# Second-key codes masked into the row products' bank, and turned one-hots made from codes

## The chip, the core and the metric

One NeuronCore of a Trainium2 chip runs the whole layer as one program. Its engines work from queues of their own and wait for each other by semaphores: PE (TensorE, matrix products; PEld is its weight loads), DVE (VectorE), ACT (ScalarE), POOL (GpSimd) and SP (SyncE, which here only issues DMAs). The metric is the device time of the program in microseconds (us), the median of the runs.

## The reference, cut to what matters

The layer ends in a PEER feed-forward block over 256 tokens. Each token has 8 heads; each head picks 16 experts out of 128 x 128, so 128 experts a token, each named by a first key (0 to 127) and a second key (0 to 127):

```python
top, pos = lax.top_k(cand, PEER_TOPK)
eidx = jnp.take_along_axis(cidx, pos, axis=-1)      # i1 * 128 + i2
gate = jax.nn.softmax(top, axis=-1)
...
u = jnp.take(expert_u, idx, axis=0)
act = jax.nn.gelu(jnp.einsum('td,tkd->tk', h_t, u), approximate=False)
vv = jnp.take(expert_v, idx, axis=0)
return jnp.einsum('tk,tkd->td', g * act, vv)
```

The kernel takes 896 of the 2048 columns of `expert_u` and 1104 of `expert_v` as dense products of all experts with all tokens, and picks from them; the other columns it gathers expert by expert.

## The kernel before, in words

**Dense part, keys.** PE multiplies 128 tiles of `expert_u` (one for each first key j, line 1405) with the tokens; ACT stores each as `dense[:, b, j // 2, :, j % 2]` (line 916): partition = second key, and for a token a row of 128 first keys. Meanwhile DVE finds the experts (`route`), gathers of the other columns run on POOL (`gather`, line 628) and DVE multiplies and sums each gathered row with the tokens (`dots`, line 1883, 256 of them). 202 (`LATE`) of them are done ahead of the stage below.

**The picking stage** runs over q, 64 groups of four tokens. Its PE loop is at lines 1450 to 1460. For each q it issues, in this order:
- `spread_keys(q + 1)` (line 1389): one bf16 product of digit codes with a code table gives a bank of four 128 x 128 scores. ACT turns these into one-hots of the first key, `hot` (`one_hot`, line 896, Relu with a bias). The codes are 8 numbers an expert and lie in a tile of 128 partitions of which the rest is zero; SP loads one group's codes with each `code_tile` (line 497) from a DRAM scratch into which ACT wrote them (line 906).
- `key_rows(q)` (line 1417): four f32 products `hot` x `dense`, one a token, into bank 5 or 6: partition = one of the token's 128 experts, columns = 128 second keys.
- `turn_one_hot(q)` (line 1424): four f32 transposes of `hot` into bank 7; ACT copies the bank over the token's part of `dense` (`keep_turned`, line 925).
- from q = 37 on also `token_weights(q - 37)` (line 1447): four f32 products of weighted one-hots of the second key with the turned one-hots; ACT stores them (`keep_weights`, line 930). They are the weights of the last stage.

DVE in the same loop: `pick(q)` (line 1891) takes from each row of the bank the column of the second key: four instructions, each compare with `iota`, multiply and sum. Then, except where q stands in `NO_DOT`, one dot, and from q = 36 on `weigh(q - 36)`: weighted one-hots, of which DVE makes those tokens (line 1941) that `pool_tokens` doesn't give to POOL (line 670). PE and DVE are at most two groups apart (banks 5 and 6); there are three buffers of weighted one-hots.

The last 5 + 32 groups of `token_weights` follow after the loop. Then comes **the last stage**: 1536 products of the weights with the tiles of `expert_v` (line 1473), which SP loads in a ring of four (line 514), while POOL gathers the other columns and DVE sums them (line 1957).

An f32 product is two instructions in the trace (x8 for four products); a transpose is one.

Of the kernel before, what the change touches and what calls it, by code (L numbers as in the profile page):

```python
# [100 lines left out]
def build_layer(nc, x, cols, ada, w_in, w_tail, lora_up, keys,  # L101
                u_dense, u_rows, v_dense, v_rows, out, codes):
    with ExitStack() as ctx:
# [43 lines left out]
        h2T = hT  # L147
        colp = new(NCOL)
# [88 lines left out]
        code = [colp[:, 0:2 * P].bitcast(BF16), view(route_at + 8 * P, 2 * P).bitcast(BF16)]  # L237
        assert route_at + 10 * P <= take(0)
        eq = new(2 * TOPK, TOPK)
        iota, one_minus = new(P), new(1)  # L240
# [5 lines left out]
        digit_at = [take(0) - TB * KTOP, take(2 * KTOP)]  # L246
        digits = [view(a, 2 * KTOP).bitcast(BF16).rearrange("p (t k) -> p t k", t=4) for a in digit_at]
        code_w = [ones[:, n * KTOP // 2:(n + 1) * KTOP // 2].bitcast(BF16) for n in range(2)]
# [10 lines left out]
        kept_tile = [view(a, KU, P) for a in kept_at]  # L259
        gate, idx1f, idx2f = (view(front_at + n * TB * KTOP, TB, KTOP) for n in range(3))  # L260
# [9 lines left out]
        spare = ring_at + 2 * KU * P  # L270
        assert ring_at + VD <= spare and spare + 2 * P <= ring_at + SL
# [66 lines left out]
        digits_made, digits_saved = sem("first_key_digits_made"), sem("first_key_digits_saved")  # L338
        code_land = [sem(f"first_key_code_landed{n}") for n in range(4)]
        code_zero = sem("code_tile_zeroed")  # L340
# [47 lines left out]
        def _(sp):  # L388
# [99 lines left out]
            def code_tile(q):  # L488

                b, t = divmod(4 * q, P)  # L490
                if q == 0:
                    sp.wait_ge(code_zero, 2)
                    sp.wait_ge(digits_saved, 16 * TB)
                if q >= 4 and q % 2 == 0:
                    sp.wait_ge(spread, q - 2)
                rows = code[q // 2 % 2][4 * (q % 2):4 * (q % 2) + 4, :]
                sp.dma_start(rows.rearrange("r (t k) -> r t k", t=4), codes[b, t:t + 4].rearrange("t r k -> r t k")).then_inc(code_land[q % 4], 16)

            loaded = [j for j in range(NKEYS) if j not in KEPT]
            for n, j in enumerate(loaded):  # L500
                if n >= len(u_tile):
                    sp.wait_ge(tile_ps, loaded[n - len(u_tile)] + 1)
                    product_tile(j)
                if j == NKEYS - 5:
                    for q in range(4):
                        code_tile(q)

            for q in range(4, T // 4):
                code_tile(q)
# [18 lines left out]
        def _(pool):  # L528
# [114 lines left out]
            high, low, coded, part = (view(a, P) for a in (digit_at[0], digit_at[0] + P, digit_at[1], digit_at[1] + P))  # L643
            number(nc.gpsimd.iota(high, [[2, 8], [0, 16]], base=0, channel_multiplier=0, allow_small_or_imprecise_dtypes=True))
            number(nc.gpsimd.iota(low, [[0, 8], [2, 16]], base=0, channel_multiplier=0, allow_small_or_imprecise_dtypes=True))
            nc.gpsimd.memset(colp[:, 0:2 * P], 0.0).then_inc(code_zero, 1)
            for n in range(2):
                settled()
                number(nc.gpsimd.affine_select(out=coded, in_=high, compare_op=ALU.is_equal, fill=0.0, base=-4 * n, pattern=[[0, P]], channel_multiplier=1))
                number(nc.gpsimd.affine_select(out=part, in_=low, compare_op=ALU.is_equal, fill=0.0, base=-4 * n - 2, pattern=[[0, P]], channel_multiplier=1))  # L650
                settled()
                number(nc.gpsimd.tensor_tensor(coded, coded, part, ALU.add))
                for r in (1, 3):
                    settled()
                    number(nc.gpsimd.affine_select(out=coded, in_=coded, compare_op=ALU.not_equal, fill=-1.0, base=-4 * n - r, pattern=[[0, P]], channel_multiplier=1))
                settled()
                number(nc.gpsimd.tensor_copy(code_w[n], coded))
            assert made[0] == NUMBERS
            pool.wait_ge(w_used, WOUT + 16 + 5)
# [42 lines left out]
        def _(act):  # L702
# [188 lines left out]
            def one_hot(q):  # L891

                act.wait_ge(spread, q + 1)
                if q >= 2:
                    act.wait_ge(turned, q - 1)
                nc.scalar.activation(hot[q % 2].rearrange("p a b -> p (a b)"), bank(0), ACT.Relu, bias=one_minus).then_inc(hot_out, 1)

            for j in range(NKEYS):
                act.wait_ge(tile_ps, j + 1)
                if j == (junk_at - half_at[1]) // (2 * P) * 2:  # L900
                    act.wait_ge(u_dot, EARLY)
                if j == NKEYS - D // P:
                    act.wait_ge(picked, 8)
                    act.wait_ge(digits_made, TB)
                    for b in range(TB):
                        act.dma_start(codes[b], digits[b]).then_inc(digits_saved, 16)
# [15 lines left out]
            def keep_turned(q):  # L922

                act.wait_ge(turned, q + 1)
                nc.scalar.activation(by_token(q), bank(7).rearrange("p (t k e) -> p k t e", t=4, e=2), ACT.Copy).then_inc(turn_out, 1)
# [54 lines left out]
        def _(pe):  # L980
# [400 lines left out]
            pe.wait_ge(sc_out, 2 * 4)  # L1381
            def spread_keys(q):

                if q % 2 == 0:
                    for n in range(2):
# [22 lines left out]
            def key_rows(q):  # L1408
# [3 lines left out]
                else:  # L1412
                    pe.wait_ge(picked_out, 4 * (q - 1))
# [721 lines left out]
```

## Time and profile before

| | |
|---|---|
| median of 3 runs | 1918.75 us (1918.11 to 1919.34) |
| profiled execution: its time / its span | 1919.74 us / 1918.0 us |
| busy: PE, DVE, POOL, ACT | 95%, 69%, 40%, 18% of the span |
| HBM traffic | 317 GB/s over the span |

The busy shares are averages over stages with different limits, so they are read by stage: the end of the dense `expert_u` products is at 1223 us, the end of the picking loop at about 1378 us, the last stage starts at 1421.7 us and ends at 1909.7 us. What the engines wait for in a stage tells its limit. Granted TensorE clock over the span: 0.984 of full speed.

### The profile page before, as it was taken

Reading aid. Unit: us, or ns where it says so; the run is one execution under the profiler, and the core shown is the slowest. Engines: PE = TensorE matmul, PEld = TensorE weight load, DVE = VectorE, ACT = ScalarE, POOL = GpSimd, SP = SyncE. Lnnn points to the kernel's source line nnn. Section 1 sums busy time; section 2 is a strip of 40 time slices with the busy share of each in tenths; the row PEclk is TensorE's granted clock in tenths of the full one; section 3 lists DMA queues with packets and bytes.
Section 4 is the critical chain, followed back from the end, with each engine's and each line's share of the span. In section 5 each row is a group of like instructions: output and inputs, shape, how many; then the busy total and the mean of one; then the engine's idle time right before and its main releaser. Section 6 shows DMA issues by size and latency. Waiting matters only on the chain.

```text
span 1918.0 us, 28107 instructions
## 1 busy us (share of the span) xinstructions
PE 1826.6 (95%) x10734; PEld 1409.4 (73%) x10753; DVE 1322.7 (69%) x2642; ACT 347.2 (18%) x778; POOL 768.4 (40%) x786
## 2 busy tenths in 40 slices
PE   3899999999999999999999999989899999999997
PEld 3787788787885458888888888778876666656664
DVE  5855666666663333598999985799986666666666
ACT  3022222222222020011111111365530000000001
POOL 2002212222111000465444443338778865744573
PEclk8789999999999999999999999999999999999999
DMA  9956656765581963999999999877559999999996
GB/s 394 420 208 263 228 201 248 293 256 214 220 351 56 421 237 138 375 327 409 393 404 407 410 407 410 303 213 212 177 166 408 409 408 409 409 408 409 409 407 276
DMA packets 125948, 609.59 MB, mean 318 GB/s; under 512 B 16896, under 2 KB 17280, under 8 KB 102784
## 3 DMA queue, kind: packets, MB, share of 16 engines
q1 hardware_dynamic: 67776, 330.59, 44.3%
q0 software_dynamic: 57344, 274.76, 37.4%
q10 hardware_dynamic: 704, 2.52, 0.3%
q8 instruction: 86, 1.41, 0.3%
q14 instruction: 38, 0.31, 0.0%
HBM read 603.35 MB, written 4.46 MB: 317 GB/s over the span
## 4 chain that ended last, share of the span: by engine, by line
PE 78%; DMA 8%; DVE 7%; POOL 4%; issue 1%; ACT 1%; SPq 0%; DVEq 0%; ACTq 0%; POOLq 0%
PE ps L1473 22%; PE ps L1405 20%; PE ps L1053 15%; PE ps L1102 6%; PE ps L1293 6%; DMA arena<-in_v_dense 3%; POOL arena L670 3%; PE ps L1141 3%; DMA arena<-in_ada 2%; DVE arena L1534 2%; DVE ps L1891 2%; POOL arena L628 2%; DVE arena L1883 2%; PE ps L1447 1%; DMA arena<-in_w_in 1%
## 5 line engine op out<-in xcount | busy, mean ns | idle before, releaser
L1473 PE MATMUL ps<-arena 128*128 128x368 f32 x1536 | 477.4, 473 | 8.4 <-DMA arena<-in_v_dense 7.7
L1473 PEld LDWEIGHTS ps<-arena 128*128 128x128 f32 x1536 | 300.8, 196 | 183.6 <-DMA arena<-in_v_dense 11.4
L1957 DVE SCALAR_TENSOR_TENSOR arena<-arena 128x944 f32<-128x944 f32 x254 | 305.2, 1202 | 173.5 <-DMA arena<-in_v_rows,arena 170.3
L628 POOL DMA_INDIRECT arena<-in_u_rows,arena x256 | 259.2, 1012 | 333.7 <-DVE arena L1883 269.8
L1405 PE MATMUL ps<-arena 128*128 128x256 f32 x1792 | 387.4, 379 | 0.6 <-DMA arena<-in_u_dense 0.6
L628 POOL DMA_INDIRECT arena<-in_v_rows,arena x256 | 319.2, 1247 | 160.5 <-DVE arena L1957 117.1
L1405 PEld LDWEIGHTS ps<-arena 128*128 128x128 f32 x1792 | 340.3, 190 | 47.2 <-DMA arena<-in_u_dense 1.0
L1053 PE MATMUL ps<-arena 128*128 128x256 f32 x1440 | 348.3, 386 | 2.3 <-DMA arena<-in_w_in 2.3
L1883 DVE SCALAR_TENSOR_TENSOR arena<-arena,ps 128x1152 f32<-128x1152 f32 x208 | 277.4, 1350 | 47.2 <-DMA arena<-in_u_rows,arena 44.7
L1053 PEld LDWEIGHTS ps<-arena 128*128 128x128 f32 x1440 | 261.5, 190 | 40.6 <-DMA arena<-in_w_in 4.1
L1513 DVE SCALAR_TENSOR_TENSOR arena<-arena 128x2048 f32<-128x2048 f32 x60 | 143.6, 2393 | 29.7 <-DMA arena<-in_ada 29.2
L1102 PE MATMUL ps<-arena 128*128 128x512 f32 x256 | 115.2, 598 | 0.0
L916 ACT ACTIVATE arena<-ps 128x256 f32<-128x256 f32 x128 | 52.0, 406 | 329.9 <-PE ps L1405 302.9
L1293 PE MATMUL ps<-arena 128*128 128x256 f32 x512 | 111.4, 379 | 0.0
L1293 PEld LDWEIGHTS ps<-arena 128*128 128x128 f32 x512 | 96.9, 190 | 13.0
L601 POOL TENSOR_TENSOR arena<-arena 128x256 f32<-128x256 f32 x40 | 39.1, 978 | 130.5 <-PE ps L1141 94.8
L780 ACT ACTIVATE arena<-ps 128x256 f32<-128x256 f32 x152 | 55.5, 382 | 189.9 <-PE ps L1141 138.9
L1102 PEld LDWEIGHTS ps<-arena 128*128 128x128 f32 x256 | 46.9, 190 | 51.0 <-issue 49.9
L1534 DVE SCALAR_TENSOR_TENSOR arena<-arena 128x512 f32<-128x512 f32 x112 | 75.0, 746 | 10.3 <-DMA arena<-in_ada 10.2
L1657 DVE TENSOR_TENSOR arena<-ps,arena 128x256 f32<-128x256 f32 x40 | 17.0, 425 | 90.8 <-PE ps L1141 90.8
L1141 PEld LDWEIGHTS ps<-arena 64*64 64x64 f32 x2112 | 50.4, 133 | 39.6 <-issue 35.1
L1417 PE MATMUL ps<-arena 128*128 128x128 f32 x512 | 70.6, 279 | 9.0 <-DVE ps L1891 7.6
(270 smaller groups left out, 1752.1 us busy)
## 6 DMA issues: line engine op xcount, KB each, us to landing
arena<-in_ada SPq DMA_DIRECT2D x96, 1024.0 KB, 7.4
arena<-in_v_dense SPq DMA_DIRECT2D x128, 552.0 KB
arena<-in_u_dense SPq DMA_DIRECT2D x128, 448.0 KB, 11.5
arena<-in_w_in SPq DMA_DIRECT2D x45, 1024.0 KB, 7.3
arena<-in_w_tail SPq DMA_DIRECT2D x32, 1024.0 KB, 9.0
arena<-in_w_in SPq DMA_DIRECT2D x12, 512.0 KB, 16.5
arena<-in_u_rows,arena POOLq DMA_INDIRECT x256
arena<-in_v_rows,arena POOLq DMA_INDIRECT x256
```

Source lines behind the costliest of these rows:

```text
L628: nc.gpsimd.indirect_dma_start(out=row, out_offset=None, in_=table[:, :], in_offset=bass.IndirectOffsetOnAxis(ap=i32(idx[:, b, k:k + 1]), ...
L1053: last = mm(bank(b, 0, T), w[:, k, :], hT[:, k, :], start=(k == 0), stop=(k == KC - 1))
L1102: return mm(bank(OUT_BANKS[g][b]), yT[:, OUT_K[n], b * P:(b + 1) * P], w, start=(n == 0), stop=(n == KC - 1))
L1141: last = mm(out(w, a, q), l(HALVES[w], a, q), r(HALVES[w], a, q), start=True, stop=True)
L1293: last = mm(bank(b0 + s // 2, (s % 2) * T, (s % 2) * T + T), w[:, kk, s * P:(s + 1) * P], h2T[:, k, :], start=(k == 0 and s % 2 == 0), sto ...
L1405: last = mm(bank(5 + j % 2, 0, T), w[:, k, :], h2T[:, k, :], start=(k == 0), stop=(k == KU - 1))
L1417: last = mm(bank(5 + q % 2, i * P, (i + 1) * P), hot[q % 2][:, i, :], dense[:, b, :, t, :], start=True, stop=True)
L1473: last = mm(sums(b)[:, g, :], dense[:, b, j // 2, :, j % 2], w[:, g * VG:(g + 1) * VG], start=(j == 0), stop=(j == NKEYS - 1))
L1513: ins = stt(dst, ring[:, slot, :], silu_c[:, k:k + 1], dst, ALU.mult, ALU.add)
L1534: v0.done(stt(a, row, silu_c[:, k:k + 1], a, ALU.mult, ALU.add), name)
L1883: stt(row, row, 1.0, h, ALU.mult, ALU.mult, accum_out=actv[:, b, k:k + 1]).then_inc(u_dot, 1)
L1957: stt(total[b], row, w, total[b], ALU.mult, ALU.add).then_inc(v_sum, 1)
```

## The change: what it does

- Each expert has now four digits (two of each key), centred, and their squares: 8 rows x 4 tokens in 32 partitions, and a 33rd row of ones. A code tile holds four groups (`CG`), so that SP loads 16 tiles and not 64, in two buffers. A table has four variants, one for each token of a group; the 33rd row brings in what was ACT's bias.
- `spread_keys` becomes four bf16 products of 128 columns, one a token, over 33 partitions.
- `key_rows` begins with one bf16 product of 512 columns over 33 partitions, codes x `second_w` (scaled by 2^100): it puts 0 where a column is the expert's second key and a huge negative number elsewhere. The four f32 products are added on top of it in the same bank.
- `pick` becomes one maximum over 512 elements, four results.
- `turn_one_hot` becomes one bf16 product of 512 columns over 33 partitions, codes x `first_w`; ACT makes the one-hot from it while it copies (Relu with a bias, not Copy).
- POOL makes the tables ahead of its first gather (22 operations, many four times as wide, where there were 14), DVE makes 4 digits and not 2, and its bias is dropped. ACT writes the codes of the first 128 tokens at tile 64 and those of the others at tile 112 (both at 112 before).
- DVE waits, after 190 of the 202 early dots, for the codes to be saved, and then sets a row of ones on which SP's second code tile waits.
- `NO_DOT` skips other groups, and POOL makes one of four weighted one-hots in even groups up to q = 25 and two in odd ones (two in all before).

```diff
+        code = [view(a, 2 * KTOP).bitcast(BF16).rearrange("p (g k) -> p g k", g=CG) for a in code_at]
...
+        first_w, second_w = (view(a, 2 * P).bitcast(BF16).rearrange("p (t k) -> p t k", t=4) for a in table_at)
...
+            def code_tile(m):
+
+                b, t = divmod(m * 4 * CG, P)
+                if m == 0:
                     sp.wait_ge(digits_saved, 16 * TB)
+                if m < len(code):
+                    sp.wait_ge(code_one, m + 1)
+                else:
+                    sp.wait_ge(turned, CG * (m - 1))
+                sp.dma_start(code[m % len(code)][0:32], codes[b, t:t + 4 * CG].rearrange("(g t) r k -> (t r) g k", t=4)).then_inc(code_land[m % len(code)], 16)
...
                 if q >= 2:
-                    act.wait_ge(turned, q - 1)
-                nc.scalar.activation(hot[q % 2].rearrange("p a b -> p (a b)"), bank(0), ACT.Relu, bias=one_minus).then_inc(hot_out, 1)
+                    act.wait_ge(y_ps, q - 1)
+                nc.scalar.activation(hot[q % 2].rearrange("p a b -> p (a b)"), bank(0), ACT.Relu, bias=cst[:, 3:4]).then_inc(hot_out, 1)
...
+            def code_of(q):
+                return code[q // CG % len(code)][0:33, q % CG, :]
+
             def spread_keys(q):
 
-                if q % 2 == 0:
-                    for n in range(2):
-                        pe.wait_ge(code_land[(q + n) % 4], 16 * (q // 4 + 1))
+                if q % CG == 0:
+                    pe.wait_ge(code_land[q // CG % len(code)], 16 * (q // CG // len(code) + 1))
                 if q:
                     pe.wait_ge(hot_out, q)
-                mm(bank(0), code_w[q % 2], code[q // 2 % 2], start=True, stop=True).then_inc(spread, 1)
+                for i in range(4):
+                    last = mm(bank(0, i * P, (i + 1) * P), first_w[0:33, i, :], code_of(q), start=True, stop=True)
+                last.then_inc(spread, 1)
...
-                    pe.wait_ge(picked_out, 4 * (q - 1))
+                    pe.wait_ge(picked_out, q - 1)
+                mm(bank3(5 + q % 2, 4), code_of(q), second_w[0:33], start=True, stop=False)
                 pe.wait_ge(hot_out, q + 1)
                 for i in range(4):
                     b, t = divmod(4 * q + i, P)
-                    last = mm(bank(5 + q % 2, i * P, (i + 1) * P), hot[q % 2][:, i, :], dense[:, b, :, t, :], start=True, stop=True)
+                    last = mm(bank(5 + q % 2, i * P, (i + 1) * P), hot[q % 2][:, i, :], dense[:, b, :, t, :], start=False, stop=(i == 3))
                 last.then_inc(y_ps, 1)
...
-                for i in range(4):
-                    last = nc.tensor.transpose(bank(7, i * P, (i + 1) * P), hot[q % 2][:, i, :], ident)
-                last.then_inc(turned, 1)
+                mm(bank3(7, 4), code_of(q), first_w[0:33], start=True, stop=True).then_inc(turned, 1)
...
-                for i in range(4):
-                    t = 4 * q + i
-                    keyed = bank(5 + q % 2, i * P, (i + 1) * P)
-                    stt(keyed, iota, idx2T[:, t:t + 1], keyed, ALU.is_equal, ALU.mult, accum_out=val1T[:, t:t + 1]).then_inc(picked_out, 1)
+                V.tensor_reduce(val1T[:, 4 * q:4 * q + 4], bank3(5 + q % 2, 4), AX.X, ALU.max).then_inc(picked_out, 1)
...
-            V.memset(view(route_at + 8 * P, 2 * P), 0.0).then_inc(code_zero, 1)
-            dots(ndot[0], LATE)
+            V.memset(code[0][32:33], 1.0).then_inc(code_one, 1)
+            dots(ndot[0], LATE - 12)
+            dve.wait_ge(digits_saved, 16 * TB)
+            V.memset(code[1][32:33], 1.0).then_inc(code_one, 1)
+            dots(LATE - 12, LATE)
...
-NO_DOT = (0, 3, 6, 9, 12, 15, 18, 21, 24, 27)
+NO_DOT = (0, 4, 8, 12, 16, 20, 24, 28, 62, 63)
...
-    return (2, 3) if q < P // 4 - LAG - 1 else (3,) if q < P // 4 or q % 3 else ()
+    return (2, 3) if q < P // 4 - LAG - 1 and q % 2 else (3,) if q < P // 4 or q % 3 else ()
```

## Rows read from the trace of the kernel before

**Rows 1.** Busy by stage: window, length, PE, PEld, DVE, ACT, POOL, PEclk, DMA, GB/s

```profile
1223.40:1303.20 79.80, 65.27 (x485) 57.44 (x496) 77.40 (x362) 46.37 (x78) 27.63 (x31) 0.98 0.68 208
1303.20:1378.00 74.80, 68.89 (x537) 62.87 (x546) 74.80 (x314) 45.51 (x77) 63.84 (x73) 1.00 0.69 212
1378.00:1421.70 43.70, 37.96 (x307) 36.51 (x307) 39.88 (x138) 24.28 (x40) 30.26 (x32) 0.96 0.27 75
1421.70:1909.70 488.00, 479.90 (x1664) 303.04 (x1664) 310.49 (x259) 6.25 (x14) 310.75 (x249) 1.00 1.00 398
```

**Rows 2.** Chain of waits in the loop's first part: start us, us, what

```profile
1255.77 2.21 DVE ps L1891 x16
1257.98 1.22 DVE arena L1883 x2
1259.19 1.13 DVE ps L1891 x8
```

**Rows 3.** Timeline of one unhindered PE group: start us, us, engine, line, form, count

```profile
1225.92 0.60 PE L1424 MATMUL ps<-arena 128*128 128x128 f32 x4
1226.35 0.38 PE L1389 MATMUL ps<-arena 128*128 128x512 bf16 x1
1226.57 1.06 PE L1417 MATMUL ps<-arena 128*128 128x128 f32 x8
1227.46 0.60 PE L1424 MATMUL ps<-arena 128*128 128x128 f32 x4
```

**Rows 4.** Timeline of one group with token weights, in brackets idle time before

```profile
1321.24 1.35 DVE L1883 SCALAR_TENSOR_TENSOR arena<-arena,ps 128x1152 f32<-128x1152 f32 x1
1322.52 0.60 DVE L1941 TENSOR_SCALAR arena<-arena 128x128 f32<-128x128 f32 x2
1323.17 1.03 POOL L628 DMA_INDIRECT arena<-in_u_rows,arena  x1 [0.16 <-issue]
1323.19 0.97 PEld L1447 LDWEIGHTS ps<-arena 128*128 128x128 f32 x8 [0.40 <-POOL arena L670]
1324.24 1.63 POOL L670 TENSOR_SCALAR arena<-arena 128x128 f32<-128x128 f32 x2
1326.04 1.00 POOL L628 DMA_INDIRECT arena<-in_u_rows,arena  x1 [0.17 <-issue]
```

**Rows 5.** Timeline of DVE in `route`: a reduction of 512 elements

```profile
1116.46 0.68 DVE L1828 TENSOR_REDUCE arena<-arena 128x32 f32<-128x512 f32 x1
```

**Rows 6.** Timeline of PE earlier: products over 64 partitions between products over 128

```profile
316.34 0.59 PE L1245 MATMUL ps<-arena 128*128 128x256 f32 x2
316.87 0.18 PEld L1075 LDWEIGHTS ps<-arena 64*128 64x128 f32 x1 [0.33 <-issue]
316.87 0.48 PE L1075 MATMUL ps<-arena 64*128 64x256 f32 x1
317.19 0.38 PE L1075 MATMUL ps<-arena 64*128 64x256 f32 x1
317.50 0.70 PE L1081 MATMUL ps<-arena 128*128 128x256 f32 x2
```

**Rows 7.** Timeline of PE at the loop's end

```profile
1378.01 1.13 PE L1447 MATMUL ps<-arena 128*128 128x128 f32 x8 [0.66 <-issue]
1381.12 4.25 PE L1447 MATMUL ps<-arena 128*128 128x128 f32 x22 [1.71 <-issue]
```

**Rows 8.** Waits, 1223:1300 (us in total, times, longest); one in the timeline

```profile
PE ps L1435 <- DVE arena L1925: 2.3, 1, 2.3
1228.72 0.10 PEld L1389 LDWEIGHTS ps<-arena 128*128 128x128 bf16 x1 [0.90 <-DMA arena<-first_key_codes]
```

**Rows 9.** Timeline ahead of the stage: POOL's first gather, DVE's dot 190, SP's codes

```profile
768.38 1.17 POOL L628 DMA_INDIRECT arena<-in_u_rows,arena  x1 [36.12 <-DVE arena L1830]
1195.15 1.36 DVE L1883 SCALAR_TENSOR_TENSOR arena<-arena,ps 128x1152 f32<-128x1152 f32 x1 [1.05 <-DMA arena<-in_u_rows,arena]
1197.88 0.63 SPq L497 DMA_DIRECT2D arena<-first_key_codes  x2
```

More of the change, by code:

```diff
@@ L147, in build_layer @@
         h2T = hT
+        NCOL_AT = take(0)
         colp = new(NCOL)
@@ L245, in build_layer @@
         actv, wv = new(TB, KTOP), new(TB, KTOP)
-        digit_at = [take(0) - TB * KTOP, take(2 * KTOP)]
-        digits = [view(a, 2 * KTOP).bitcast(BF16).rearrange("p (t k) -> p t k", t=4) for a in digit_at]
-        code_w = [ones[:, n * KTOP // 2:(n + 1) * KTOP // 2].bitcast(BF16) for n in range(2)]
+        digit_at = take(2 * KTOP) - TB * KTOP
+        digits = view(digit_at, 4 * KTOP).bitcast(BF16).rearrange("p (d s k) -> p d s k", d=4, s=2)
+        code_at = [route_at + 8 * P, digit_at + TB * KTOP]
+        code = [view(a, 2 * KTOP).bitcast(BF16).rearrange("p (g k) -> p g k", g=CG) for a in code_at]
         assert take(0) <= ring_at + 3 * SL
@@ L337, in build_layer @@
         spread, hot_out = sem("first_keys_spread"), sem("one_hot_ready")
[L338 to L340 removed]
+        digits_made, digits_saved = sem("key_digits_made"), sem("key_digits_saved")
+        code_land = [sem(f"key_codes_landed{n}") for n in range(len(code))]
+        code_one = sem("code_row_of_ones")
         y_ps, picked_out = sem("key_rows_ready"), sem("products_picked")
@@ L504, in _ @@
                 if j == NKEYS - 5:
[L505 to L509, printed above, removed]
+                    for m in range(len(code)):
+                        code_tile(m)
+            for m in range(len(code), T // 4 // CG):
+                code_tile(m)
             for j in range(NKEYS, 2 * NKEYS):
@@ L901, in _ @@
                     act.wait_ge(u_dot, EARLY)
+                if j in (NKEYS // 2, NKEYS - D // P):
+                    b = j // (NKEYS - D // P)
+                    act.wait_ge(digits_made, b + 1)
+                    act.dma_start(codes[b], digits.rearrange("p d s k -> p (d s) k")).then_inc(digits_saved, 16)
                 if j == NKEYS - D // P:
                     act.wait_ge(picked, 8)
-                    act.wait_ge(digits_made, TB)
-                    for b in range(TB):
-                        act.dma_start(codes[b], digits[b]).then_inc(digits_saved, 16)
                     for c in range(2 * 4):
@@ L924, in keep_turned @@
                 act.wait_ge(turned, q + 1)
-                nc.scalar.activation(by_token(q), bank(7).rearrange("p (t k e) -> p k t e", t=4, e=2), ACT.Copy).then_inc(turn_out, 1)
+                nc.scalar.activation(by_token(q), bank(7).rearrange("p (t k e) -> p k t e", t=4, e=2), ACT.Relu, bias=cst[:, 3:4]).then_inc(turn_out, 1)
             def keep_weights(q):
@@ L1853, in make_digits @@
                 settle()
-                r(V.tensor_copy(hf, u32(hu)))
-                r(V.tensor_copy(lf, u32(lu)))
+                r(V.tensor_copy(part, u32(whole)))
                 settle()
-                r(V.tensor_copy(digits[b][:, 0, :], hf))
-                r(tt(digits[b][:, 1, :], hf, hf, ALU.mult))
-                r(V.tensor_copy(digits[b][:, 2, :], lf))
+                for n, middle in enumerate((3.5, 7.5)):
+                    half = part.rearrange("p (a n) k -> p n a k", n=2)[:, n, :, :]
+                    r(ts(half, half, middle, None, ALU.subtract))
@@ L1860, in make_digits @@
                 settle()
-                tt(digits[b][:, 3, :], lf, lf, ALU.mult).then_inc(digits_made, 1)
+                if b:
+                    dve.wait_ge(digits_saved, 16)
+                else:
+                    dve.wait_ge(numbers, NUMBERS)
+                r(V.tensor_copy(digits[:, :, 0, :], part))
+                tt(digits[:, :, 1, :], part, part, ALU.mult).then_inc(digits_made, 1)
             def gate_sums(b):
```

87 lines of the change are left out of this document (45 added, 42 removed).

## The prediction

> **What bounds the kernel now.** I read the busy times by stage first [rows 1]. The last stage, 488 us, has PE busy 479.9 us and the DMA engines at their full share: both are at their limit, the change touches neither, so whatever start it gets it takes as long. The picking loop ends at 1378 us, 43.7 us ahead of that start. So the change is decided between 1223.4 and 1378 us, and moves the end one for one. Of that stretch rows 1 has two parts: 79.8 us without token weights (37 groups, up to 1303.2 us) and 74.8 us with them (26 intervals between token products).
>
> In the first part DVE is busy 77.4 of 79.8 us, and the chain of waits runs through DVE alone [rows 2]: 2.21 + 1.22 + 1.13 us and a second 1.22 us are three groups, three picks and two dots, 1.93 us a group. PE could go faster: in a group in which nothing holds it, the turning takes 1226.35 - 1225.92 = 0.43 us, the spreading 0.22, the row products 0.89, together 1.54 us [rows 3]. In the second part DVE has no idle time at all [rows 1], and POOL none either: from one gather to the next 2.87 us, of which 1.63 us are two weighted one-hots [rows 4]. PE's weight loads wait 0.40 us for POOL [rows 4], so a PE group there is worth 2.87 - 0.40 = 2.47 us: 1.54 and 0.93 for the token products.
>
> **The change part by part.** *DVE and POOL.* Three picks and two dots in 5.78 us, a dot being 1.28 us (start to start, 1321.24 to 1322.52 [rows 4]), make a pick 1.07 us. The maximum has 512 elements; the only row with as many is 0.68 us [rows 5], from SBUF, not PSUM. I take 0.68 (bounds 0.6 to 0.8). Three groups of four with a dot: DVE needs 0.68 + 0.75 x 1.28 = 1.64 us a group in the first part, and with 2.5 of four weighted one-hots at 0.26 (two from 1322.52 to the next pick at 1323.03, a little less than the row's 0.60) 0.68 + 1.28 + 0.64 = 2.60 in the second. POOL, with one and two one-hots in turn, comes to 2.87 - 0.41 = 2.46. All of these bounds fall; what is late next is PE.
>
> *PE, its streams.* Row products 0.89 as before. The mask is 512 bf16 columns like the old spreading, 0.22; the turning becomes the same, 0.22, for 0.43. The spreading goes from one product of 512 columns to four of 128, each with its own weights. No such product is in the trace: 0.055 each if only the columns count (a quarter of 0.22), 0.11 if as slow as one 128-column transpose (0.43 / 4). I take 0.07, nearer the lower end, as a bf16 weight load lasts 0.10 us [rows 8] and an f32 one 0.18 [rows 6]; so 0.28. Together 0.89 + 0.22 + 0.22 + 0.28 = 1.61 us for 1.54: PE's own work doesn't shrink. The Trainium skill (TensorE: Matmul & The Clock Gate, Back-to-back issue gap) gives about 81 ns for a weight load with its 128-column product in a stream; by that the spreading would be 0.32 us and the sum below 2.5 us more.
>
> *PE, the change of form.* Now every code product runs over 33 partitions, the others over 128; before, all in this loop ran over 128 (the codes lay in a zeroed tile). The trace has no 33, but it has products over 64 amid products over 128 [rows 6]. There a 256-column product follows its like after 0.21 us (the second of line 1245 starts at 316.34 + 0.59 - 0.38 = 316.55). The first over 64 starts 0.32 after that, 0.11 late; it lasts 0.48 and not 0.38, because its weights are loaded in the open (load and product start together at 316.87): 0.10 more. Back again: 317.50 is 0.31 after 317.19, 0.10 late, and line 1081's first product costs 0.70 - 0.38 - 0.21 = 0.11 extra. A trip to the other form and back costs 0.42 us. Here the weights on the way in are bf16, so I take 0.36 (bounds: 0.2, if all weights are loaded under other work, and 0.42). By the order of the loop, turning, spreading and the next mask stand together: one trip a group in the first part. Token products stand between turning and spreading: two trips a group in the second. The Trainium skill (TensorEngine Tiling (Array Packing), Key Properties) says that a change of tiling mode drains the engine, and lists modes of 128, 64 and 32 rows; by it 33 rows run as 64 and drain. The row above carries the price, that sentence only the guess that 33 behaves like 64.
>
> So PE needs 1.61 + 0.36 = 1.97 us a group in the first part and 1.61 + 0.93 + 0.72 = 3.26 in the second, above DVE's 1.64 and 2.60 and POOL's 2.46.
>
> *Sum.* First part: 37 x 1.97 = 72.9, and what stays beside the groups: 2.3 us in which PE waits for the first 128 tokens' weights [rows 8] and about 0.7 for its two lone transposes. 75.9 for 79.8: 3.9 us less. Second part: 26 x 3.26 = 84.8 for 74.8: 10.0 more. End of the loop: token products 27 start 3.1 us after those of 26 [rows 7], 1.71 of it idle, because DVE still has a dot in groups 62 and 63; the new `NO_DOT` takes these away: 1.7 less. Net 4.4 us more: 1919.74 us of the profiled execution become 1924.1. That execution was 1.0 us above the median of the runs, so 1923.
>
> *Priced at nothing.* POOL's longer table making: it idles 36 us ahead of its first gather [rows 9]. Even with all 22 operations at four times today's length it ends inside that time; past it, gathers start later. DVE's two further digits, some 2 us (an estimate: eight operations of 512 and 256 elements by the 0.68 row, less the dropped bias): DVE has the slack to 1223 us, as its dots wait there for gathers (1.05 us before dot 190 [rows 9]). The new wait of DVE for the saved codes: ACT issues them at tile 112 as before, 16 tiles ahead of the loop; behind that wait stand 12 dots and the second row of ones, and for that waits SP, with the last four dense tiles in its queue. DVE passes at 1196.5, SP gets there at 1197.9 [rows 9]: 1.4 us of margin, then each us later is up to one us for PE. Code tiles in the loop: SP fetches after the last turning of a buffer, three groups ahead of the use, 5.9 us. In the trace PE once waits for codes, until 1228.7 [rows 8], that SP can ask for only after group 1's spreading, at the loop's start (1223.4): 5.3 us. It fits, barely. ACT's Relu for Copy adds about 0.1 us to two instructions that have time under 1.97.
>
> **The rivals.**
> *No price for the change of form.* 33 partitions may be run in the form of 128, or drain nothing. Then all three engines meet: 1.66 us a group by DVE and PE in the first part (64.4 us with the 3.0 beside, 15.4 less), 2.62 in the second (68.1, 6.7 less), and 1.7 at the end: 23.8 less, 1895. For it: no product of 33 in the trace. Against it: the row with 64 has its load in the open both ways.
> *Half the price.* Draining 0.2, weights loaded meanwhile: 0.16 x (37 + 52) = 14 us less than forecast, 1909. For it: weights are loaded ahead everywhere in this loop; against it: rows 6, where they aren't.
> *Narrow spreading.* The four weight loads of 128 columns don't hide under 128 bf16 columns. At 0.11 each, 0.15 x 63 = 9.6 us more: 1932. It is at 0.055 that the sum falls by 3.8 to 1919.
> *Codes late.* From 5.6 us of landing on, each us costs a us in each of nine tiles of the first part: 8 us would make 1944. Against it: after the first groups the DMA engines have a share of 0.68 [rows 1].
> That the change doesn't pick what it says has no time of its own.
>
> **How the numbers follow.** Forecast 1923 (its own range 1917 to 1929) 0.40; half the price 1903 to 1917, 0.17; no price 1890 to 1903, 0.18; narrow spreading 1929 to 1940, 0.20; codes late or the start held up 0.05. A measurement of this kernel can tell 0.2%, 3.8 us, from no change: faster is under 1914.9, slower above 1922.6. Faster: 0.18 and most of the half price, 0.30. Slower: just over half of the forecast, narrow spreading, late codes: 0.48. Same: 0.22. The range that leaves out 0.2: 1897 (half of the no-price case) to 1934 (two thirds of the narrow one).
>
> **What would show it.** In the profile after: DVE with idle time in both parts, waiting for the row products; PE's code products in a form of 33 rows, with an idle gap of its own ("issue") and weight loads in the open on both sides; groups of 1.97 and 3.26 us; the maximum at 0.68; the last stage at 488 us again. Wrong is the forecast if row products follow the mask at 0.22 without a gap (then 1895), if four spreading products take 0.44, or if PE waits for codes.

## The result and the profile after

The changed kernel takes 1924.49 us (median of 9 runs, 1921.09 to 1926.50), the kernel before 1918.68 us beside it (9 runs, 1917.01 to 1921.46): a ratio of 1.0024, 95% interval 1.0016 to 1.0032. It is slower, by just over what a measurement of this kernel can tell. Its profiled execution took 1921.23 us (span 1919.5), the second shortest of the nine, so the rows below show less of the difference than the medians do: 1.5 us of 5.8.

Busy times by stage of the changed kernel (window, its length, busy us and count for PE, PEld, DVE, ACT, POOL, then PEclk, DMA share, GB/s):

```profile
1225.50:1286.00 60.50, 60.50 (x459) 43.93 (x458) 52.10 (x87) 40.70 (x65) 21.55 (x23) 1.00 0.73 227
1286.00:1309.00 23.00, 21.57 (x113) 15.52 (x113) 16.57 (x32) 11.53 (x18) 11.54 (x13) 0.70 0.62 188
1309.00:1380.00 71.00, 71.00 (x515) 53.80 (x514) 60.30 (x127) 43.17 (x71) 46.99 (x53) 1.00 0.61 193
1423.60:1911.20 487.60, 480.23 (x1664) 303.05 (x1664) 310.36 (x259) 6.23 (x14) 316.55 (x249) 1.00 1.00 398
```

Against [rows 1] the roles have changed: PE shows no idle time in the first and third window, and DVE, which had none in the second part before, is busy 60.3 of 71 us. The last stage is 487.6 us for 488.0. The second window is new: its granted clock is 0.70, where the kernel before has 0.98 over its whole first part.

DVE in the loop (line, operation, shapes, count, busy us, mean ns, then the idle time before them and what ended it):

```profile
L1908 DVE TENSOR_REDUCE arena<-ps 128x4 f32<-128x512 f32 x63 | 43.4, 689 | 29.1 <-PE ps L1444 26.4 <-issue 2.6
```

The pick is 0.69 us, forecast 0.68, and DVE now waits for PE's row products. PE's timeline of one group of the first part (line 1450 is the turning, 1414 the spreading, 1440 the mask, 1444 the row products):

```profile
1248.72 0.39 PE L1450 MATMUL ps<-arena 33*128 33x512 bf16 x1
1248.95 0.38 PE L1414 MATMUL ps<-arena 33*128 33x128 bf16 x4
1249.17 0.38 PE L1440 MATMUL ps<-arena 33*128 33x512 bf16 x1
1249.48 1.16 PE L1444 MATMUL ps<-arena 128*128 128x128 f32 x8
1250.57 0.39 PE L1450 MATMUL ps<-arena 33*128 33x512 bf16 x1
```

From turning to turning it is 1.85 us. The four narrow products of the spreading take 1249.17 - 1248.95 = 0.22 us, 0.055 each. The row products start 0.31 us after the mask, where the other code products take 0.22: 0.09 late. They last until 1250.57, 1.09 us, where [rows 3] have 0.89. Their first weight load starts together with them, behind 0.26 us without a load:

```profile
1249.48 0.97 PEld L1444 LDWEIGHTS ps<-arena 128*128 128x128 f32 x8 [0.26 <-issue]
```

Both ends of the trip to another form are there, as in [rows 6]. In the second part it is made twice (line 1472 is the token products):

```profile
1327.76 0.39 PE L1450 MATMUL ps<-arena 33*128 33x512 bf16 x1
1328.07 1.16 PE L1472 MATMUL ps<-arena 128*128 128x128 f32 x8
1329.16 0.39 PE L1414 MATMUL ps<-arena 33*128 33x128 bf16 x4
1329.40 0.38 PE L1440 MATMUL ps<-arena 33*128 33x512 bf16 x1
1329.70 1.16 PE L1444 MATMUL ps<-arena 128*128 128x128 f32 x8
1330.80 0.39 PE L1450 MATMUL ps<-arena 33*128 33x512 bf16 x1
```

3.04 us a group, from turning to turning; there too PE waits for nobody. What the forecast didn't have is in the clock (busy times in short windows, PEclk third from the end):

```profile
1288.00:1292.00 4.00, 2.57 (x17) 1.52 (x17) 3.17 (x6) 2.81 (x6) 0.94 (x1) 1.00 0.86 288
1292.00:1296.00 4.00, 4.00 (x27) 3.07 (x27) 3.07 (x6) 1.95 (x3) 1.14 (x2) 0.77 0.21 77
1296.00:1300.00 4.00, 4.00 (x18) 2.76 (x17) 3.11 (x6) 1.26 (x2) 3.75 (x5) 0.50 0.50 147
1304.00:1308.00 4.00, 4.00 (x18) 3.17 (x18) 2.48 (x6) 0.69 (x1) 1.20 (x2) 0.53 0.60 182
```

From 1294 to 1308 us PE runs at the lower of its two levels (0.50, 1.2 GHz), and a group's row products take 2.0 us and not 1.09. Just before, PE stood still twice: 0.77 us behind ACT, which loaded a table for the GELU (1.28 us, from 1286.78) ahead of its one-hots, and 0.66 us for DVE's weights:

```profile
1289.02 0.40 PE L1414 MATMUL ps<-arena 33*128 33x128 bf16 x4 [0.77 <-ACT arena L917]
1291.70 0.33 PE L1460 MATMUL ps<-arena 128*128 128x128 f32 x1 [0.66 <-DVE arena L1943]
```

### The profile page after: what moved, and what is told of

It is laid out like the page before. It is cut to its first block, busy times and chain, and to the rows that moved or that the text cites. A ratio compares the mean times of both kernels' runs of the same rounds, so it can differ in the third digit from the quotient of the medians.

```text
span 1919.5 us, 27685 instructions
## 1 busy us (share of the span) xinstructions
PE 1844.6 (96%) x10817; PEld 1399.5 (73%) x10817; DVE 1299.5 (68%) x2204; ACT 352.8 (18%) x778; POOL 771.8 (40%) x780
## 4 chain that ended last, share of the span: by engine, by line
PE 85%; DMA 8%; DVE 3%; ACT 1%; issue 1%; POOL 1%; SPq 0%; DVEq 0%; ACTq 0%; POOLq 0%
PE ps L1498 22%; PE ps L1431 19%; PE ps L1075 15%; PE ps L1124 6%; PE ps L1315 6%; PE ps L1444 4%; DMA arena<-in_v_dense 3%; PE ps L1163 3%; PE ps L1472 3%; DMA arena<-in_ada 2%; DVE arena L1559 2%; DMA arena<-in_u_dense 1%; PE ps L1450 1%; DMA arena<-in_w_in 1%; PE ps L1414 1%
## 5 line engine op out<-in xcount | busy, mean ns | idle before, releaser
L1498 PEld LDWEIGHTS ps<-arena 128*128 128x128 f32 x1536 | 300.7, 196 | 183.3 <-DMA arena<-in_v_dense 11.4
L632 POOL DMA_INDIRECT arena<-in_v_rows,arena x256 | 324.9, 1269 | 154.2 <-DVE arena L1975 109.2
L1431 PEld LDWEIGHTS ps<-arena 128*128 128x128 f32 x1792 | 339.9, 190 | 51.2 <-DMA arena<-in_u_dense 3.4
L1075 PEld LDWEIGHTS ps<-arena 128*128 128x128 f32 x1440 | 261.5, 190 | 40.4 <-DMA arena<-in_w_in 3.8
L1315 PEld LDWEIGHTS ps<-arena 128*128 128x128 f32 x512 | 96.9, 190 | 13.0
L1124 PEld LDWEIGHTS ps<-arena 128*128 128x128 f32 x256 | 46.9, 190 | 51.0 <-issue 49.9
L1444 PEld LDWEIGHTS ps<-arena 128*128 128x128 f32 x512 | 64.4, 194 | 17.5 <-issue 17.5
```

The lines of the kernel that those rows point to most:

```text
L632: nc.gpsimd.indirect_dma_start(out=row, out_offset=None, in_=table[:, :], in_offset=bass.IndirectOffsetOnAxis(ap=i32(idx[:, b, k:k + 1]), ...
L1075: last = mm(bank(b, 0, T), w[:, k, :], hT[:, k, :], start=(k == 0), stop=(k == KC - 1))
L1124: return mm(bank(OUT_BANKS[g][b]), yT[:, OUT_K[n], b * P:(b + 1) * P], w, start=(n == 0), stop=(n == KC - 1))
L1315: last = mm(bank(b0 + s // 2, (s % 2) * T, (s % 2) * T + T), w[:, kk, s * P:(s + 1) * P], h2T[:, k, :], start=(k == 0 and s % 2 == 0), sto ...
L1431: last = mm(bank(5 + j % 2, 0, T), w[:, k, :], h2T[:, k, :], start=(k == 0), stop=(k == KU - 1))
L1444: last = mm(bank(5 + q % 2, i * P, (i + 1) * P), hot[q % 2][:, i, :], dense[:, b, :, t, :], start=False, stop=(i == 3))
```

## The experiments

Each is told with the edit to the changed kernel, if nothing else is said. All were run beside the kernel before, whose median was 1918.4 to 1920.7 us in these comparisons.

**e1_pad128: no change of form.**

```diff
-                return code[q // CG % len(code)][0:33, q % CG, :]
+                return code[q // CG % len(code)][0:128, q % CG, :]
...
-            V.memset(code[0][32:33], 1.0).then_inc(code_one, 1)
+            V.memset(code[0], 1.0).then_inc(code_one, 1)
```

(`first_w` and `second_w` are taken over 128 rows likewise, and `code[1]` is filled like `code[0]`.)

> The changed kernel with its code products (spreading, mask, turning) over 128 partitions instead of 33; the tables are zero in the rows that are added and the code tiles hold ones there, so the same is computed. Theory A, the change of form between 33 and 128 rows costs 0.30 us a trip there and back: without it PE needs 1.55 us a group in the first part (1.845 with it) and 2.45 in the second (3.04 with it); then DVE is late next, at about 1.65 and 2.60 us. 37 x 0.19 + 26 x 0.44 = 18 us less: about 1906 us. The row products' first weight load stands beside earlier products again and starts before the product itself. Rival B, the code products are slow in themselves, whatever their rows: groups of 1.85 and 3.04 us as in the changed kernel, 1924 us.

1900.80 us, ratio 0.9899 (0.9885 to 0.9913). PE's timeline:

```profile
1246.63 1.05 PE L1444 MATMUL ps<-arena 128*128 128x128 f32 x8
1247.53 0.38 PE L1450 MATMUL ps<-arena 128*128 128x512 bf16 x1
1247.74 0.38 PE L1414 MATMUL ps<-arena 128*128 128x128 bf16 x4
1247.96 0.38 PE L1440 MATMUL ps<-arena 128*128 128x512 bf16 x1
1248.18 1.05 PE L1444 MATMUL ps<-arena 128*128 128x128 f32 x8
```

1.55 us from row products to row products, with the same operations on the same columns: mask 0.22, row products 0.90, no gap; and the first weight load of the row products starts 0.22 us ahead of them:

```profile
1247.96 1.08 PEld L1444 LDWEIGHTS ps<-arena 128*128 128x128 f32 x8
```

So a trip to 33 rows and back costs 1.85 - 1.55 = 0.30 us, and rival B falls. The busy times of its two parts show what is late next:

```profile
1226.30:1286.00 59.70, 55.42 (x478) 46.86 (x485) 56.53 (x97) 45.43 (x72) 24.36 (x26) 1.00 0.84 276
1297.00:1357.00 60.00, 56.58 (x483) 51.14 (x491) 57.94 (x126) 41.63 (x68) 48.66 (x55) 1.00 0.78 247
```

DVE is nearly full in both, and the groups with tokens come at 2.52 and 2.82 us in turn, 2.67 in the mean. This version is 18.5 us faster than the kernel before, which ran beside it, and 23.7 us faster than the changed one, which ran in another comparison (24 us by the two ratios).

**e2_pad64 and e3_pad65: from how many rows on.** As e1_pad128, with 64 and with 65 for 128.

> As e1_pad128, but with 64 partitions. Theory A1, 33 rows run in the form of 64 and only that form differs from 128: the same as the changed kernel, groups of 1.85 and 3.04 us, 1924 us. Rival A2, it is the odd number of rows that costs: then as e1_pad128, about 1906 us.

> As e1_pad128, but with 65 partitions for the code products: one more than the 64 of e2_pad64, which kept its groups at 1.85 and 3.04 us. Theory A3, there are only two forms here, up to 64 rows and above: 65 rows run like 128, groups of 1.55 us where nothing holds PE, about 1901 us. Rival: every number of rows other than 128 pays for the change: groups of 1.85 and 3.04 us, 1921 us.

64 rows: 1921.49 us (1.0006, 0.9995 to 1.0017); 65 rows: 1901.62 us (0.9913, 0.9899 to 0.9928). PE's timelines, first of 64, then of 65 rows:

```profile
1248.62 0.38 PE L1440 MATMUL ps<-arena 64*128 64x512 bf16 x1
1248.92 1.16 PE L1444 MATMUL ps<-arena 128*128 128x128 f32 x8
1250.01 0.39 PE L1450 MATMUL ps<-arena 64*128 64x512 bf16 x1
```

```profile
1249.30 0.38 PE L1440 MATMUL ps<-arena 65*128 65x512 bf16 x1
1249.51 1.06 PE L1444 MATMUL ps<-arena 128*128 128x128 f32 x8
1250.41 0.38 PE L1450 MATMUL ps<-arena 65*128 65x512 bf16 x1
```

From mask to row products 0.30 us with 64, 0.21 with 65; from row products to turning 1.09 and 0.90. Theories A1 and A3 hold: 33 rows behave like 64 and 65 like 128, and one row more is worth 18 us by the ratios, 20 by the medians.

**e4_order: one trip for two.**

```diff
                 key_rows(q)
-                turn_one_hot(q)
...
                 if q >= P // 4 + LAG:
                     token_weights(q - P // 4 - LAG)
+                turn_one_hot(q)
```

> The changed kernel with the token products issued ahead of the turning, so that each group of the second part has its three code products in a row (turning, spreading, next mask) and one trip between the forms in place of two. Theory A (the price belongs to the trip): 26 x 0.30 = 7.8 us less, groups of 2.74 us in the second part, first part as before: 1916.5 us. Rival B (the price belongs to the products over 33 rows, or to the row products): no difference, 1924 us.

1918.95 us (0.9997, 0.9988 to 1.0006). Two groups of its second part:

```profile
1326.32 1.16 PE L1444 MATMUL ps<-arena 128*128 128x128 f32 x8
1327.32 1.12 PE L1472 MATMUL ps<-arena 128*128 128x128 f32 x8
1328.37 0.39 PE L1450 MATMUL ps<-arena 33*128 33x512 bf16 x1
1329.12 1.16 PE L1444 MATMUL ps<-arena 128*128 128x128 f32 x8
1330.35 1.13 PE L1472 MATMUL ps<-arena 128*128 128x128 f32 x8
1332.17 1.16 PE L1444 MATMUL ps<-arena 128*128 128x128 f32 x8
```

The group from 1326.32 takes 2.80 us, 0.24 less than with two trips, most of the 0.30 of theory A. The next takes 3.05: its token products start 1.23 us after the row products for 1.00, and DVE ends the last of the three one-hots that it weighs in such a group at 1330.25. So the trip is gone in both, but every second group then waits for DVE, which the expectation missed: 2.93 us in the mean and not 2.74.

**e9_turn: one half of the change undone, on e1_pad128.**

```diff
-                mm(bank3(7, 4), code_of(q), first_w[0:33], start=True, stop=True).then_inc(turned, 1)
+                for i in range(4):
+                    last = nc.tensor.transpose(bank(7, i * P, (i + 1) * P), hot[q % 2][:, i, :], ident)
+                last.then_inc(turned, 1)
```

(ACT's `one_hot` waits for `turned` again, as in the kernel before.)

> e1_pad128 with one part of the change undone: the turned one-hots come from four transposes again (0.43 us a group on PE) and not from one code product (0.22). Theory G, PE stands at the limit with DVE and POOL close behind: PE's group without token weights goes from 1.55 to 1.76 us, above DVE's 1.65, with them from 2.52 to 2.73 in every second group (the others stay at POOL's 2.82): 37 x 0.1 + 13 x 0.2 = 6 us more than 1900.8, 1907 us. Rival H, the turning is hidden behind DVE and POOL: 1901 us, and the maximum alone, without the turning from codes, is the whole gain.

1905.32 us (0.9925, 0.9911 to 0.9940): 4.5 us more than e1_pad128, for theory G. One group of the first part:

```profile
1250.19 0.60 PE L1451 MATMUL ps<-arena 128*128 128x128 f32 x4
1250.62 0.39 PE L1414 MATMUL ps<-arena 128*128 128x128 bf16 x4
1251.96 0.27 PE L1451 MATMUL ps<-arena 128*128 128x128 f32 x1
```

1.77 us from turning to turning, PE being the bound (first part 70.23 us for 66.54); the groups with tokens keep their mean of 2.67, where theory G had 2.6 us more in all. The 2.82 us that the expectation calls POOL's are DVE's: in e1_pad128 the token products of the longer groups start 0.1 us after DVE has made the last of its three one-hots (1325.22 after 1325.13). Of the 18.5 us that separate e1_pad128 from the kernel before, the turning from codes is worth 4.5 when it alone is undone (across two comparisons, so only to within some 4 us); the rest, 14.0, is the pick with what goes with it, which no run takes by itself.

**e6_digits and e7_pad_digits: the stretch of DVE ahead of the stage.** In the changed kernel and in e1_pad128:

```diff
                 r(V.tensor_copy(part, u32(whole)))
+                between()
...
                 r(V.tensor_copy(digits[:, :, 0, :], part))
+                between()
```

(`between` makes two dots each time, for the second 128 tokens only.)

> The changed kernel with two dots each put at two places inside the digits of the second 128 tokens on DVE, which stand 3.4 us in a row there (2.1 us in the kernel before). Theory C, the 2.1 us by which the picking starts later (1225.5 us for 1223.4) come in part from that stretch: DVE frees no row buffer in it, the gathers pause 5.2 us (3.7 before), and the DMA engines that set the pace of this stage fall to 329 GB/s; between 1115 and 1130 us they move 0.55 MB less than before, 1.3 us of their work. Then no pause over 4 us, and the picking starts at about 1224.0: 1.5 us less, 1923 us. Rival D, the later start has another cause (the codes' loads, the order of SP's queue): the start stays at 1225.5, 1924.5 us.

> e1_pad128 (1900.8 us) with the dots of e6_digits inside the second 128 tokens' digits. Theory C, the gathers' pause in the digits costs the DMA engines 1.3 us of work in a stage whose pace they set: about 1899.5 us. Rival D, that stage has room for it: no difference, 1901 us.

1920.79 us (1.0007, 0.9991 to 1.0023; 12 runs from 1913.99 to 1930.48) and 1899.35 us (0.9906, 0.9891 to 0.9921). POOL's first gather behind the digits, first in the changed kernel, then in e6_digits (in brackets the idle time before it):

```profile
1122.73 0.94 POOL L632 DMA_INDIRECT arena<-in_u_rows,arena  x1 [5.24 <-DVE arena L1903]
```

```profile
1123.20 0.94 POOL L632 DMA_INDIRECT arena<-in_u_rows,arena  x1 [2.88 <-DVE arena L1905]
```

The pause shrinks from 5.24 to 2.88 us, and the slowest 5 us of the DMA engines behind it go at 380 GB/s for 329. So the traffic is as theory C has it. The time can't be told from the changed kernel's: the start came at 1224.5 us, but the starts of the other profiles lie between 1221.6 and 1232.3 whatever they do here (1223.4 in e4_order, which keeps the long pause). Much of that spread is older, as the dense `expert_u` products start anywhere between 832.0 and 837.4 us. A better measure is how long tiles 104 to 112 of them take, which follow the digits. With the old digits (the kernel before, e11_retune) and with dots inside the new ones (e6_digits, e7_pad_digits) it is 24.2 us, PE's own pace. With the new digits and no dots inside them it is 26.8 us in the changed kernel, 28.7 in e2_pad64, 27.6 in e9_turn and 25.2 in e4_order, but 24.2 in e1_pad128, e3_pad65, e5_relu and e10_nodot. So PE stalls only behind the long pause, yet not behind each: that is for theory C, and too few profiles to show it. The 1.45 us by which e7_pad_digits is ahead of e1_pad128 lie inside their intervals.

**e5_relu: the table load ahead of the fall of the clock.**

```diff
-                nc.scalar.activation(wv[:, b, :], actv[:, b, :], ACT.Gelu).then_inc(gelu_done, 1)
+                nc.scalar.activation(wv[:, b, :], actv[:, b, :], ACT.Relu).then_inc(gelu_done, 1)
```

> The changed kernel with a Relu in place of the GELU over the picked products (GELU is left out, so the output is not the reference's), which needs no table load on ACT between picks. Theory E: the fall of the granted clock to 0.50 from 1294 to 1308 us, after PE's pauses of 0.77 us (behind the table load) and 0.66 us (behind DVE's weights), follows from these pauses: with the first gone the fall is rarer or shorter, the runs' mean clock rises from 0.981 to about 0.985, and the time falls by some 5 us to 1919. Rival F: the fall comes from the stream of products over 33 rows itself or from anything but that pause: clock of 0.981 as before, and at most the 0.8 us of the pause, 1923 to 1924 us.

1917.49 us (1.0001, 0.9987 to 1.0015; 12 runs), mean clock 0.984. In its profile the clock stays at 1.00 through the loop, and the first part takes 72.28 us for 74.97. That is as theory E has it, but it doesn't settle it: of the twelve runs two still went at 0.978 and 0.979, the one of 1929.03 us among them. And e2_pad64, with both pauses (0.77 and 0.66 us), keeps 1.00 behind them. The profiles with rows above 64 say something of the length. e1_pad128 has a longer pause behind the table load (1.3 us) and keeps 1.00; e3_pad65 has the same pause and falls, but gets its clock back quickly, as a row product of 1.91 us among those of 1.06 shows:

```profile
1279.29 0.40 PE L1414 MATMUL ps<-arena 65*128 65x128 bf16 x4 [1.32 <-ACT arena L917]
1282.80 1.91 PE L1444 MATMUL ps<-arena 128*128 128x128 f32 x8
1285.58 1.06 PE L1444 MATMUL ps<-arena 128*128 128x128 f32 x8
```

**e10_nodot: the former `NO_DOT`.**

```diff
-NO_DOT = (0, 4, 8, 12, 16, 20, 24, 28, 62, 63)
+NO_DOT = (0, 3, 6, 9, 12, 15, 18, 21, 24, 27)
```

> The changed kernel with the former NO_DOT, so that DVE has a dot in groups 62 and 63 again. Theory I, the dots held the end of the loop: from the start of the 27th token products to the start of the last stage the kernel before takes 43.67 us and the changed one 41.04; with the dots back about 43.7, 2.6 us more, and the groups before stay at 1.85 and 3.04 us, because PE sets them. Rival: the end came nearer because PE arrives late anyway and DVE is done by then: 41.0 us, no difference.

1928.77 us (1.0035, 1.0018 to 1.0051). The end of its loop:

```profile
1394.23 1.16 PE L1472 MATMUL ps<-arena 128*128 128x128 f32 x8
1436.42 3.99 PE L1498 MATMUL ps<-arena 128*128 128x368 f32 x12 [0.69 <-ACT arena L952]
```

From 1394.23 to the last stage at 1436.42 it is 42.2 us, 1.15 more than the 41.04 of the changed kernel: less than half of the 2.6 that theory I wanted, so the two dots are only part of what became shorter there. Most of this run's length is something else, its clock (10 us windows), and 2.5 us a later start of the loop, told of below:

```profile
1290.00:1300.00 10.00, 8.57 (x44) 5.72 (x44) 6.76 (x13) 5.28 (x9) 3.63 (x4) 0.71 0.81 282
1300.00:1310.00 10.00, 10.00 (x42) 7.30 (x41) 5.28 (x12) 3.18 (x5) 7.01 (x8) 0.50 0.53 163
1320.00:1330.00 10.00, 10.00 (x47) 7.55 (x46) 5.24 (x11) 3.78 (x6) 3.40 (x5) 0.58 0.31 108
```

The same fall, behind the same two pauses (0.77 and 0.66 us), lasts 34 us here; four groups with tokens take 5.5 us each.

**e11_retune: the two tables alone, in the kernel before.** `NO_DOT` as in the change, and in `pool_tokens`:

```diff
-    return (2, 3) if q < P // 4 - LAG - 1 else (3,) if q < P // 4 or q % 3 else ()
+    return (2, 3) if q < P // 4 - LAG - 1 and q % 2 else (3,) if q < P // 4 or q % 3 else ()
```

> The kernel before with the two tables of the change alone: the new NO_DOT, and POOL weighting one and two one-hots in turn in place of two. Theory J, DVE and POOL both stood at their limit in the second part: POOL's group falls to 2.46 us, DVE's rises by half a weighted one-hot from 2.87 to 3.0 us; 26 x 0.13 = 3.4 us more there, 2.6 us less at the end of the loop: about 1919.5 us, no difference. Rival K, POOL alone set the 2.87 us: 2.6 us a group, 26 x 0.27 = 7 us less and 2.6 at the end, 1909 us; then the tables would be a gain without the change.

1924.40 us (1.0023, 1.0014 to 1.0033): slower than the kernel before. The groups with tokens take 3.00 and 3.07 us in turn, as theory J has it, with DVE without idle time:

```profile
1304.90:1381.80 76.90, 67.39 (x525) 61.58 (x534) 76.90 (x321) 44.32 (x75) 51.69 (x60) 1.00 0.63 202
```

That it isn't "no difference" comes from the first part, which the expectation left out: DVE bounds that too, has two dots more there (2 x 1.28 us), and it takes 83.28 us for 79.83. The end of the loop gives 2.2 us back (41.5 for 43.7). The tables fit a kernel in which DVE has room, and cost 3.7 us in one in which it hasn't.

## Why the prediction was right, and by how much its steps were off

The bound and the mechanism came as forecast, and the time within 2 us. The closeness and the sign are in part luck. Three terms (the spreading, the trips, the token products) were too dear by some 10 us together, 37 x 0.12 and 26 x 0.22. Three things that the sum didn't have, or had too small, took 9 of them back: a fall of the clock (5.1 us), a later start (2.1) and what lies beside the groups (1.9). Without the fall the same sum is no slowdown any more, as the last column shows. In us of the profiled executions:

| step | forecast | measured | at a steady clock |
|---|---|---|---|
| start of the loop | 0 | +2.1 | |
| first part (79.83 before) | -3.9 | -4.9 (74.97) | -6.6 (73.19, e2_pad64) |
| second part, 26 intervals (74.81) | +10.0 | +7.3 (82.11) | +4.2 (26 x 3.04) |
| loop end to last stage (43.67) | -1.7 | -2.6 (41.04) | |
| last stage (488.0) | 0 | -0.4 | |
| sum | +4.4 | +1.5 | -3.3 (other rows as measured) |

The -3.3 leaves the kernel before a short fall of its own at its loop's end, worth some 1.5 us (below); without either, the two kernels are within what a measurement can tell. By the medians the difference is +5.8, as this execution lies 3.3 us below the median of its kernel. That the sign isn't in the price of the trips alone is seen in e2_pad64 too, which has the groups of the changed kernel and is not told from the kernel before (1.0006, 0.9995 to 1.0017).

**What bounds the kernel.** Right: PE in both parts, DVE idle and waiting for row products. DVE's and POOL's limits fell as worked out; e1_pad128, in which PE is quick enough, meets DVE's at 2.67 us with tokens (forecast 2.60).

**The pick.** 0.69 us for 0.68; to the next instruction's start it holds DVE for 0.60, the forecast's lower bound (e1_pad128). A reduction of as many elements from SBUF [rows 5] was a good price for one from PSUM.

**The streams of PE.** Mask and turning 0.22 each, as forecast. The spreading was the first mis-sized term: 0.28 taken, 0.22 measured, the lower bound, in which only columns count. Over 63 groups 3.8 us. The Trainium skill (TensorE: Matmul & The Clock Gate, Back-to-back issue gap) gives 81 ns for such a product with its weight load in a stream; here it is 55 ns (0.22 us for four), so the measurement decides, and the rival of narrow spreading falls. (Its own product, 0.15 x 63, is 9.5 us and not 9.6.) The token products are 0.89 us in e1_pad128 where nothing holds them, for 0.93 taken: 26 x 0.04 = 1.0 us.

**The change of form.** The step that took the gain away, and its mechanism was right: gaps of 0.09 us and first loads in the open, one trip a group in the first part and two in the second. Its size was the second mis-sized term: 0.36 taken from [rows 6], 0.30 measured by e1_pad128. That is 0.06 x 89 trips, 5.3 us. e2_pad64 and e3_pad65 turn the guess that 33 behaves like 64 into a measurement. The Trainium skill (TensorEngine Tiling (Array Packing), Key Properties) says that changing the tiling mode drains the engine; these runs agree, at 0.30 us there and back, without showing what the engine does in it. "Half the price" and "no price" fall as readings of this kernel. As a time, "no price" is what e1_pad128 makes real: 1895 forecast, 1900.8 measured. DVE's 0.60 + 1.27 from start to start, and two gate sums, make stretches of 1.87 and 2.0 us in the first part, which the mean of 1.66 smoothed over.

**What lies beside the groups.** 3.0 us forecast in the first part; 73.19 - 37 x 1.845 = 4.9 measured at a steady clock. The wait for the first 128 tokens' weights fell to 0.66 us from 2.3 [rows 8], but 0.77 us behind ACT's table load and, in e2_pad64, 0.99 us for POOL's first one-hots stand open beside it.

**The clock.** Not in the forecast, though the kernel before has a short fall near the same place (0.98 in the first part of [rows 1]), under DVE's bound. With PE as the bound it costs: 74.97 - 73.19 = 1.8 us in the first part and 5.51 + 3.90 - 2 x 3.04 = 3.3 in the two intervals with tokens that it covers, 5.1 in this execution. Over all runs time and mean clock go together: the twelve of e6_digits go from 1913.99 us at a mean clock of 0.988 to 1930.48 at 0.976, 1.4 us for each 0.001; a line through the changed kernel's own nine gives 1.0. Those nine have 0.981 in the mean, the kernel before has 0.985 in the comparisons of the experiments. By these rates 3 to 5 us of the median are the clock's, an estimate from these runs. What brings it about is only half settled. Each fall told of here stands right behind a pause of PE, but not each pause has a fall: five profiles with 33 or 64 rows have both pauses, and four of them fell; e5_relu, with the first pause gone, did not. With narrow products the fall lasted 14 us (here and in e4_order), 17 us (e6_digits) and 34 us (e10_nodot); in e3_pad65 and in the kernel before it was over after some 3 us. Two falls in the dense products, all over 128 rows, are as short: behind a wait of 2.52 us in e2_pad64 and one of 4.98 us in e10_nodot. So the pause seems to begin it and the narrow products to draw it out; why, and why it differs so, is open, and a kernel with 33 rows and without either pause was not tried.

**Priced at nothing.** POOL's tables and ACT's Relu did cost nothing, and in the loop PE waits for no codes after the first group (e1_pad128, whose groups are shorter, waits 0.9 us for them once). Ahead of the loop the codes did cost something, and the forecast had nothing for it. PE waits there for the dense tile that SP loads right behind the first codes. The rows are of the kernel before, the changed one and e10_nodot:

```profile
1210.10 3.29 PE L1405 MATMUL ps<-arena 128*128 128x256 f32 x14 [0.59 <-DMA arena<-in_u_dense]
```

```profile
1211.57 3.29 PE L1431 MATMUL ps<-arena 128*128 128x256 f32 x14 [1.66 <-DMA arena<-in_u_dense]
```

```profile
1212.47 4.90 PE L1431 MATMUL ps<-arena 128*128 128x256 f32 x14 [4.98 <-DMA arena<-in_u_dense]
```

With the old codes it is 0.59 us, and 0.79 in e11_retune; with the new ones 1.45 to 1.75 in all kernels but e10_nodot. The first codes are 64 KB now for 16 KB (8 numbers an expert for 4: the eight rows of the old tile hold two groups), but that this is the reason was not tested. In e10_nodot DVE, late with its dots, set the second row of ones only at 1203.52 us (1195.95 in the changed kernel), SP held its queue for it until 1204.04, and the tile behind it came late. So the 1.4 us of margin that the forecast gave to this wait can be used up, and then PE pays.

The digits were a slip of argument: the forecast had DVE's slack from the rows at 1195 us [rows 9], but the digits stand at 1117 us, where DVE doesn't wait and every row buffer hangs on it. They and the fill behind them hold DVE for 3.4 us (2.1 before), the gathers pause 5.24 us (3.71 before), and the DMA engines move 0.55 MB less between 1115 and 1130 us, 1.3 us of their work. The loop's 2.1 us come apart so: this execution reached the dense products 2.1 us earlier than that of the kernel before (832.4 for 834.5), lost 2.6 us in tiles 104 to 112 behind the digits, 1.1 us at the tile behind the codes and 0.5 us elsewhere. The loss behind the codes is in each profile with the new codes, the one behind the digits only in some (e6_digits above), so that the digits cause it is not shown.

**The loop's end.** -1.7 forecast, -2.6 measured; e10_nodot gives 1.15 of it to the two dots. The rest fits a short fall of the clock that the kernel before has there (0.77 and 0.81 from 1380 to 1388 us, 0.96 over the stage in [rows 1]) and the changed one hasn't: e3_pad65, with such a fall in its loop end, takes 42.9 us for the 41.3 of e1_pad128. No run tests it by itself.

## What to carry to other kernels

Products over 33 or 64 rows between products over 128 cost 0.30 us here each time they are left and come back to, also where nothing else is late: fill the contraction with zero weights to more than 64 rows (e1_pad128 with 128, e3_pad65 with 65), or put all narrow products of an iteration side by side (e4_order). A forecast that comes out right is to be added up again with the measured terms: here the slowdown is gone from the sum without the clock's fall. When a change moves the bound to another engine, go again through what its old cover hid, here a table load, the first weights and a fall of the clock, and price it anew. And look for slack at the instruction that grows, not elsewhere on its engine: the digits at 1117 us had none, though the dots at 1195 had.

## What was not expected of the hardware

- The form goes by two sizes: 33 and 64 rows behave alike, 65 and 128 alike (1.85 and 1.55 us a group where PE is the bound).
- A bf16 product of 128 columns with weights of its own takes 0.055 us in a row of four, a quarter of one product of 512 columns.
- The clock's fall to 0.50 (1.2 GHz) differs from 14 to 34 us between executions of nearly the same loop, and an execution is longer by about 1.0 to 1.4 us for each 0.001 that its mean clock is lower.
